# A transformer-style block on eight cores: down-projection units alternated with gate/up units, pool tails given out over more groups

### What is the reference?

```python
h = rmsnorm(x, norm1_g)
proj = h @ w_in                       # 2048 -> 8192
b_a, c_a, v_a, v_b, g_a, g_b = jnp.split(proj, splits, axis=-1)
u = causal_depthwise_conv(c_a * v_a, conv_w, conv_b)      # kernel of 3 tokens
y_a = (b_a * u) @ w_a_out
p = multiscale_pool(v_b)              # mean over the last 2, 4, 8, 16 tokens (one window per 256 channels), minus the token
y_b = jnp.einsum("bsgc,gcd->bsgd", p, w_pool).reshape(B, S, D_MODEL) * pool_scale
x = x + (sigmoid(g_a + gb_a) * y_a + sigmoid(g_b + gb_b) * y_b) @ w_o
h2 = rmsnorm(x, norm2_g)
x = x + (silu(h2 @ w_ffn_gate) * (h2 @ w_ffn_up)) @ w_ffn_down   # 2048 -> 5632 -> 2048
return rmsnorm(x, final_g)
```

### What does the change do?

The unit list puts, for chunks 1 to 4, each `dn` unit behind one of the first four `ff` units of the next chunk. Both chunks' operands are then alive together, so four tiles are added to the five places (a sixth, partial place: four operands there, the three sums elsewhere), and a table says which chunk uses which place. The sums of the second pair of each interleaved chunk can be formed only once the chunk before has been read, so they go to the queue behind the last `dn` unit. The pool tails go to a queue of their own, `slow`, which is drained by a share at each step of the next three groups (two after the last `vb` unit). Small tensors move into the arena to make room.

```diff
     for c in range(NCH):
-        if c + 1 < NCH:
-            units.append(("ff", c + 1, 0))
-        units += [("dn" if c + 1 < NCH else "dl", c, u) for u in range(8 // dn_groups(c))]
-        if c + 1 < NCH:
-            units += [("ff", c + 1, f) for f in range(1, CHUNKS[c + 1])]
+        nd = 8 // dn_groups(c)
+        if c + 1 == NCH:
+            units += [("dl", c, u) for u in range(nd)]
+        elif c == 0:
+            units += [("ff", 1, 0)] + [("dn", 0, u) for u in range(nd)]
+            units += [("ff", 1, f) for f in range(1, CHUNKS[1])]
+        else:
+            for u in range(nd):
+                units += [("ff", c + 1, u), ("dn", c, u)]
+            units += [("ff", c + 1, f) for f in range(nd, CHUNKS[c + 1])]
     return units
...
-        arena = sb("arena", [128, 204 * KB], F32)
+        arena = sb("arena", [128, 207 * KB], F32)
...
-        r_act = [{k: res("act%d%s" % (i, k)) for k in HB} for i in range(5)]
+        r_act = [{k: res("act%d%s" % (i, k)) for k in HB} for i in range(6)]
...
-        def actv(slot, op):
-            return ba(120 + 7 * slot + AO[op], 512)
+        XA = {"11": 155, "12": 204, "21": 205, "22": 206}
+        XA["s3"], XA["s7"] = XA["12"], XA["21"]
+        ACT_PLACE = {0: [(3, 3), (4, 4)], 1: [(0, 0), (1, 1), (2, 2), (3, 3)], 2: [(4, 4), (5, 0), (1, 1), (2, 2)],
+                     3: [(3, 3), (0, 0), (4, 4), (1, 1)], 4: [(2, 2), (5, 3), (0, 0), (4, 4)],
+                     5: [(1, 1), (3, 3), (2, 2), (0, 0)]}
+
+        def actv(pd, op):
+            q = pd[1] if op in ("s4", "s1", "s6") else pd[0]
+            return ba(XA[op] if q == 5 else 120 + 7 * q + AO[op], 512)
...
             queue = deque()
+            slow = deque()
+            slowleft = {"n": 0}
...
                     pump(-(-len(queue) // (7 - s + 7 * left)))
+                    for _ in range(-(-len(slow) // max(1, 7 * slowleft["n"] - s))):
+                        slow.popleft()()
+                slowleft["n"] -= 1
                 return urg[6]
...
-            def pool_tail(j, s, g):
+            def pool_tail(j, s, g, queue=queue):
...
-                    urg[6].append(lambda idx=idx: pool_tail(2 * idx, 0, idx))
-                    urg[6].append(lambda idx=idx: pool_tail(2 * idx + 1, 1, idx))
+                    def tails(idx=idx):
+                        pool_tail(2 * idx, 0, idx, slow)
+                        pool_tail(2 * idx + 1, 1, idx, slow)
+                        slowleft["n"] = 3 if idx < 3 else 2
+                    urg[6].append(tails)
...
-            def act_sums(slot, odd):
-                for i in ((0, 1, 3, 4) if odd else (2,)):
+            def act_sums(slot, odd, part=None):
+                for i in ((0, 1, 3, 4) if part is None else ((0, 1), (3, 4))[part // 2]) if odd else (2,):
...
-                    if c != last_c:
+                    if c != last_c and (c == 1 or f // 2 != 1):
                         urg[6].append(lambda slot=slot, odd=odd: act_sums(slot, odd))
...
                     urg = residual(par, bk, j)
                     carry = run_group(prods, urg, carry, left=ng - 1 - g)
+                if u[2] == 3 and c + 1 != last_c:
+                    late = ACT_PLACE[c + 1][1]
+                    queue.append(lambda late=late: act_sums(late, False))
+                    for q in range(0, 4, 2):
+                        queue.append(lambda late=late, q=q: act_sums(late, True, q))
                 issue()
```

More of the change, by code:

```diff
@@ L289, in build_nc @@
         ab = arena[:, :].bitcast(BF16)
+        small = 204 * KB
+        halo = ab[:, 2 * small:2 * small + 256]
+        cnt_sb = arena[:, small + 128:small + 192]
+        inv_sb = arena[:, small + 192:small + 256]
+        rh, pos_sb, tmp16, hc16 = [arena[:, small + 256 + 16 * q:small + 272 + 16 * q] for q in range(4)]
+        ones = arena[:, small + 512:small + 640]
         def fa(kb, n, o=0):
@@ L338, in build_nc @@
         S2 = fa(152, 1024).rearrange("p (h t) -> p h t", h=2)
-        SF = fa(120, 1024).rearrange("p (h t) -> p h t", h=2)
+        SF = fa(148, 1024).rearrange("p (h t) -> p h t", h=2)
+        ones_f = fa(152, 128)
         hTh = halo[:, :].rearrange("p (k t) -> p k t", t=16)
@@ L348, in build_nc @@
         R = {nm: res(nm) for nm in ["prm", "ones", "pos", "cnt", "inv", "tmp16", "hc16", "halo", "xh", "sqh", "rh",
-                                    "P1", "P2", "bu", "warm"]}
+                                    "P1", "P2", "bu", "warm", "ones_f"]}
         r_pl = [res("pl%d" % i) for i in range(2)]
@@ L384, in build_nc @@
         AO = {"11": 0, "12": 1, "21": 2, "22": 3, "s4": 4, "s1": 5, "s6": 6, "s3": 1, "s7": 2}
-        def actv(slot, op):
-            return ba(120 + 7 * slot + AO[op], 512)
+        XA = {"11": 155, "12": 204, "21": 205, "22": 206}
[6 more added lines that the diff above has]
+            return ba(XA[op] if q == 5 else 120 + 7 * q + AO[op], 512)
+        RA = {pd: {op: r_act[pd[1] if op in ("s4", "s1", "s6") else pd[0]][op] for op in AO}
+              for v in ACT_PLACE.values() for pd in v}
         def program():
@@ L563, in program @@
             issue()
+            fin = {"on": False}
             def ones_mm(out, rhs, start, stop, reads, writes):
-                em.op("pe", lambda e: e.matmul(out, ones[:, :], rhs, start=start, stop=stop, skip_group_check=True),
-                      [R["ones"]] + reads, writes)
+                o_, r_ = (ones, R["ones"]) if not fin["on"] else (ones_f, R["ones_f"])
+                em.op("pe", lambda e: e.matmul(out, o_, rhs, start=start, stop=stop, skip_group_check=True), [r_] + reads,
+                      writes)
             def rstd(dst, src, rsrc, rdst):
@@ L1085, in scale2 @@
                         [r_x1[h][b], r_bank[6 + h], R["prm"]], [r_N[k][kk]])
-            slot_of = lambda p: (p + 3) % 5
             for i in range(5):
@@ L1095, in plain1 @@
                 tt(tS[p], bank(Bu), S2[:, 0, :], ALU.mult, [r_bank[Bu], r_S[0]], [r_tS[p]])
-                sl = slot_of(f // 2)
+                sl = ACT_PLACE[0][f // 2]
                 o = "11" if f % 2 == 0 else "21"
-                tt(actv(sl, o), tS[p], tD[p], ALU.mult, [r_tS[p], r_tD[p]], [r_act[sl][o]])
+                tt(actv(sl, o), tS[p], tD[p], ALU.mult, [r_tS[p], r_tD[p]], [RA[sl][o]])
             def plain2(f, h, Bg, Bu, p):
                 func(tS[p], bank(Bg), AF.Silu, [r_bank[Bg]], [r_tS[p]])
-                sl = slot_of(f // 2)
+                sl = ACT_PLACE[0][f // 2]
                 o = ("1" if f % 2 == 0 else "2") + str(h + 1)
-                tt(actv(sl, o), bank(Bu), tS[p], ALU.mult, [r_bank[Bu], r_tS[p]], [r_act[sl][o]])
+                tt(actv(sl, o), bank(Bu), tS[p], ALU.mult, [r_bank[Bu], r_tS[p]], [RA[sl][o]])
             def nmv(h):
@@ L1126, in program @@
                 em.hand(r_act[4][k_], r_S)
+            em.hand([r_act[5][o] for o in ("11", "12", "21", "22")],
+                    r_S + [R[o] for o in ("halo", "cnt", "inv", "rh", "pos", "tmp16", "hc16", "ones")])
             plain2(0, 1, 4, 5, 0)
@@ L1146, in program @@
             pump(2)
-            def act_sums(slot, odd):
-                for i in ((0, 1, 3, 4) if odd else (2,)):
+            def act_sums(slot, odd, part=None):
+                for i in ((0, 1, 3, 4) if part is None else ((0, 1), (3, 4))[part // 2]) if odd else (2,):
                     name, a, c, op = BSPEC[i]
-                    ra = r_act[slot]
+                    ra = RA[slot]
                     tt(actv(slot, name), actv(slot, a), actv(slot, c), op, [ra[a], ra[c]], [ra[name]])
@@ L1158, in dn_plain @@
                 w = ba(RAW[rsl(n)], 4096).rearrange("p (e q g k d) -> p e q g k d", e=2, q=2, g=4, k=2)
-                slots = [slot_of(0), slot_of(1)]
+                slots = ACT_PLACE[0]
                 rr = list(rawq(n).values())
@@ L1174, in f @@
                         return ins
-                    rd = [r_act[s][o] for s in slots for o in ("11", "12", "21", "22")]
+                    rd = [RA[s][o] for s in slots for o in ("11", "12", "21", "22")]
                     em.op("pe", f, rr + rd, [r_bank[B], r_bank[B + 1]])
@@ L1195, in program @@
                     f = u[2]
-                    slot = slot_of(pair0[c] + f // 2)
+                    slot = ACT_PLACE[c][f // 2]
                     odd = f % 2 == 1
@@ L1224, in program @@
                 ng, n2 = dn_groups(c), CHUNKS[c] // 2
-                slots = [slot_of(pair0[c] + k) for k in range(n2)]
+                slots = ACT_PLACE[c]
                 for g in range(ng):
@@ L1229, in program @@
                     prods = products(n, g * n2, n2, bk, lambda bn, k: actv(slots[k], bn),
-                                     lambda bn: [r_act[s][bn] for s in slots])
+                                     lambda bn: [RA[s][bn] for s in slots])
                     urg = residual(par, bk, j)
                     carry = run_group(prods, urg, carry, left=ng - 1 - g)
+                if u[2] == 3 and c + 1 != last_c:
```

(9 more changed lines are left out.)

### What does the profiler show before the change?

How to read it: one execution, slowest core, us unless ns; L and a number is a source line. 1 busy time by engine, 2 the same in 40 slices (tenths; PEclk the granted TensorE clock), 3 DMA queues, 4 the chain that set the end, 5 groups by cost and what they waited for, 6 DMA issues and landing times.

```text
span 1500.1 us, 19961 instructions; the slowest of 8 cores (1495.9 to 1500.1 us)
## 1 busy us (share of the span) xinstructions
PE 1437.0 (96%) x6862; PEld 646.1 (43%) x6862; DVE 1077.0 (72%) x1673; ACT 290.5 (19%) x475; POOL 276.7 (18%) x288
## 2 busy tenths in 40 slices
PE   8899999899999999999999999999999999999993
PEld 3444444344444444444444344434443444344441
DVE  4877878666667778665767986688768877886454
ACT  3511101212222223330011011101110111011143
POOL 0300000000000036620000320032003200320065
PEclk9999999999999999999999999999999999999997
DMA  9735435254555486544444444444443444344425
GB/s 236 163 60 88 79 57 96 45 96 79 83 85 91 74 228 137 93 76 84 81 89 85 82 80 92 85 78 80 91 89 74 78 93 92 75 79 92 88 57 204
DMA packets 26163, 143.04 MB, mean 95 GB/s; under 512 B 3024, under 2 KB 3280, under 8 KB 11472
## 3 DMA queue, kind: packets, MB, share of 16 engines
q0 software_dynamic: 17568, 116.40, 43.3%
q1 hardware_dynamic: 8496, 25.37, 5.0%
HBM read 249.77 MB, written 8.39 MB: 172 GB/s over the span
## 4 chain that ended last, share of the span: by engine, by line
PE 87%; issue 4%; DVE 4%; ACT 2%; POOL 2%; DMA 1%; POOLq 0%; DVEq 0%; SPq 0%; ACTq 0%
PE ps L416 73%; PE ps L619 8%; DVE arena L397 3%; PE ps L1256 2%; PE ps L1171 2%; POOL arena L397 2%; PE ps L566 1%; ACT arena L407 1%; DMA arena<-x_t 1%; DVE arena L403 0%; PE ps L590 0%; ACT ps L407 0%; ACT L407 0%; POOLq L251 0%; DVEq L193 0%
## 5 line engine op out<-in xcount | busy, mean ns | idle before, releaser
L416 PE MATMUL ps<-arena 128*128 128x512 bf16 x5360 | 1173.0, 381 | 29.3 <-DVE arena L397 27.9
L416 PEld LDWEIGHTS ps<-arena 128*128 128x128 bf16 x5360 | 522.1, 98 | 676.5 <-issue 63.7
L397 DVE TENSOR_TENSOR arena<-ps,arena 128x512 f32<-128x512 f32 (+2 forms) x660 | 451.3, 699 | 272.2 <-PE ps L416 197.0
L397 DVE TENSOR_TENSOR arena<-arena 128x1024 bf16<-128x1024 bf16 (+7 forms) x721 | 486.5, 709 | 22.3 <-ACT arena L407 9.0
L397 POOL TENSOR_TENSOR arena<-arena 128x512 f32<-128x512 f32 (+1 forms) x162 | 211.1, 1315 | 222.8 <-DVE arena L397 163.5
L437 POOL DMA_DIRECT2D arena<-wpack x105 | 57.1, 544 | 816.6 <-PE ps L416 530.8
L400 ACT COPY arena<-ps 128x512 f32<-128x512 f32 (+1 forms) x134 | 74.1, 560 | 434.5 <-PE ps L416 347.8
L619 PE MATMUL ps<-arena 128*128 128x512 bf16 x640 | 141.9, 381 | 4.5 <-DVE arena L657 2.2
L407 ACT ACTIVATE arena<-arena 128x512 f32<-128x512 f32 (+1 forms) x139 | 85.6, 625 | 244.9 <-DVE arena L397 203.1
L397 DVE TENSOR_TENSOR arena<-arena,ps 128x512 f32<-128x512 f32 x106 | 72.5, 684 | 69.4 <-PE ps L416 69.4
L619 PEld LDWEIGHTS ps<-arena 128*128 128x128 bf16 x640 | 62.4, 98 | 84.9 <-issue 13.6
(11 more groups left out here) (28 smaller groups left out, 103.2 us busy)
## 6 DMA issues: line engine op xcount, KB each, us to landing
arena<-wpack POOLq DMA_DIRECT2D x106, 1024.0 KB, 8.6
arena<-x_t SPq DMA_DIRECT2D x8, 1024.0 KB, 15.1
arena<-x_t SPq DMA_DIRECT2D x16, 512.0 KB, 14.1
out<-arena SPq DMA_DIRECT2D x32, 256.0 KB, 3.3
arena<-wpack POOLq DMA_DIRECT2D x16, 320.0 KB, 4.1
arena<-x_t SPq DMA_DIRECT2D x1, 128.0 KB, 2.5
prm<-sparams SPq DMA_DIRECT2D x1, 64.0 KB, 2.6
pos_sb<-pos SPq DMA_DIRECT2D x1, 8.0 KB, 12.2
```

The source lines that it names most:

```text
L397: em.op(eng, lambda e: e.tensor_tensor(out=out, in0=a, in1=b, op=op), reads, writes)
L416: ins = e.matmul(out, lhs(k), rhs(k), start=(start and k == 0), stop=(k == n - 1), skip_group_check=True)
```

### How fast was the old version?

| quantity | value |
|---|---|
| time, median of 3 runs | 1501.57 us |
| profiled execution, its own time | 1501.68 us |
| span of the profiled core in it | 1500.1 us |
| TensorE matmul (PE) busy | 1437.0 us, 96% |
| VectorE (DVE) busy | 1077.0 us, 72% |
| ScalarE (ACT) busy | 290.5 us, 19% |
| GpSimd (POOL) busy | 276.7 us, 18% |
| matmuls of the seven-product groups (line 416) | 5360, 1173.0 us busy, 29.3 us idle before them, 27.9 us of it waiting for DVE |
| chain that ended last | PE 87%, issue 4%, DVE 4%, ACT 2%, POOL 2%, DMA 1% |

### What was expected?

The prediction took PE to bound the kernel, with the change acting only where PE waits for VectorE (DVE). Its terms summed as 1501.6 + 12 - 8 = 1505.6 us; predicted 1505 us, range 1491 to 1515.

### Faster or slower?

Run time stayed within half a per cent, up by 0.45%.

The changed kernel is slower by 0.45%: ratio 1.0045, 95% interval 1.0023 to 1.0067, which on 1501.6 us is 6.8 us more (3.5 to 10.1). In some executions one die shows a lower granted clock, and the ratio leaves these out; the other 16 of the changed kernel lie between 1507.9 and 1511.4 us, the other 10 of the kernel before between 1500.0 and 1502.6 us. The predicted 1505 us forecast 3.4 us more, and called it no change.

A forecast was written before the change was run, and what follows sets the result against it.

The forecast's parts named there:

- no change: Whole kernel: verdict on the predicted 1505 us, within 2% of the time before, chance 0.95.
- the larger carry of a gate/up unit: Start of a down unit behind gate/up: VectorE still has three combining steps and a sum; PE loses 1.9 us, not 0.8.
- Its term for the alternation: Down units, now each behind a gate/up unit: more PE waits for VectorE, 3 x 3.5 + 1.8 = 12 us more.
- nothing piles up over four down units in a row: Down units before the change: VectorE clears its backlog in each unit's second group, leaving nothing for alternation to relieve.
- the netting of the two terms: Whole kernel: 12 us more for alternation and 8 us less for pool tails, 1501.6 + 12 - 8 = 1505.6 us.
- the one for the pool tails: Behind the last two `vb` units: spreading the tails cuts PE idle time and lower-clock time, 8 us less.
- 15.5 us of idle time and lower clock: Behind the last two `vb` units: PE idle 3.0 and 5.5 us, plus up to 7.0 us given to 1.2 GHz.
- a share rounded up: Pool tails: one tail step goes with every product step, so seven of eight or ten still fall into the first group.
- The half: Pool tails: only half of the 15.5 us taken as gain, 8 us, because VectorE stays overfull in the first group.
- the slow case at 1533 us: Interleaved down units: carries delay every step of the 16 by 2 us more than counted; chance of slower 0.02.
- the 16.4 us of waits in the down units: Faster case: alternation removes all these `dn` waits and the tails give all 15.5 us, 1470 us; chance of faster 0.03.
- clear its backlog in the second group of each down unit: Second of a down unit's two groups: VectorE catches up there, so waits do not accumulate over four units.

### Why was the prediction right in its mechanism and wrong in its verdict?

**The main cause.** Putting each down unit behind a gate/up unit made the kernel slower: with the alternation alone it took 12.2 us more (ratio 1.0081, 1.0066 to 1.0096). A down unit combines two groups of seven products in the matmul time of one gate/up unit and also forms the weight sums of the next unit, so VectorE has almost no room left in it (busy 11.58 and 11.90 us of the 12.50 us windows there). When it follows a gate/up unit it inherits three or more combining steps; behind another down unit it inherits one. Before, 4 of these 16 down units paid for that, after it all 16 did: matmul waits for VectorE in the down part went from 15.2 to 27.4 us. With the weight sums left out of these units, and nothing else changed, 2.1 us of these waits remained and the kernel took 33 us less than the changed one. The change was slower by less than the 12.2 us (6.8 us, 3.5 to 10.1) because giving the pool tails out over more groups took 6.2 us back.

**What held.** The prediction said that each down unit would now start behind the larger carry of a gate/up unit, and priced it from the profile before: 1.9, 2.9 and twice 1.5 us for the four down units of a chunk, 1.4 us where there are no operand sums. Measured were 1.92, 2.72, 1.39 and 1.39 us. Its term for the alternation was 12 us more, and 12.2 us were measured (10 to 14 us by the interval). That the two agree to 0.2 us is partly luck. Prices read from listed waits leave out 0.16 us at each of them, and before the change also a shorter stall in each later down unit (its 56 matmuls between two waits lasted 12.52 us, where 104 in one piece took 22.61 us, by which 56 take 12.2 us). These two omissions largely cancel; by the starts of the matmuls the alternation made the down part 13.2 us longer (618.1 to 631.3 us). Its claim that nothing piles up over four down units in a row also held: before, each of the later ones waits the same 0.66 us, so there was no backlog for a gate/up unit in between to relieve.

**What failed.** The step that failed is the netting of the two terms at the end: 12 us more and 8 us less were added to +4 us, and that was called "no change". The term that was mis-sized is the one for the pool tails. It was 8 us less, taken as half of 15.5 us of idle time and lower clock; with the tails alone changed the kernel took 6.2 us less (ratio 0.9959, 0.9944 to 0.9974). That interval (3.9 to 8.4 us) does not exclude 8 us by itself, but the matmul starts in that part show 6.2 us too (683.5 to 677.3 us). The reason for taking less than all was sound: a share rounded up gives one step to every product, so most still fall into the first group. The half itself was a guess, and drained in truly equal shares the tails gave 10.5 us, not 15.5. With the measured terms the sum is 12.2 - 6.2 = 6 us more, and 6.8 us (3.5 to 10.1) were measured, clear of zero. The interval is 3.3 us wide to either side, so even the forecast 4 us would have been just outside it, and should have been given as slightly slower.

Two side sums of the prediction do not come out either: the slow case at 1533 us is 16 units times 2 us on top of the time before, without the prediction's own +12 and -8 us (with them 1538 us), and the 16.4 us of waits in the down units are 16.7 us by its own terms. The forecast rests on neither.

**What the prediction did not see.** It had VectorE clear its backlog in the second group of each down unit, and described the order of the work at the unit's start: combining steps, then weight sums, while the matmuls wait. That left open whether the order or the amount makes the waits. With the weight sums held back four steps, the kernel took the same time as the changed one (ratio 1.0045), with one wait of 1.8 to 1.95 us in the unit's second group in place of three at its start. So the second group has no room to spare either: which of these steps do the work mattered little, and its amount decided.

**What stays open.** Whether alternation pays once work can really be moved from down to gate/up units was not tried. In this kernel the weight sums of a unit are formed in the unit before it, so every down unit forms those of its successor, whichever that is.

### What carries over to other kernels?

Interleaving a stage in which a helper engine is full with one in which it has room did not help here, because no work moved from the full one to the other. Look at what crosses each border (carried combining steps, preparation of the next unit): here each border with a gate/up unit brought the full unit more work, and the change quadrupled such borders. When two terms of a forecast nearly cancel, give the difference its sign, and compare it with what the runs can resolve. To tell "badly placed" from "too much", move the suspect work once and leave it out once; and when a share of a queue is rounded up, count how soon it is empty.

### What did the runs show of the hardware?

A VectorE sum of two 128x1024 bf16 operands, which takes 0.68 us in other places, took 1.15 us in the changed kernel while a GpSimd instruction ran, and the GpSimd instruction 1.57 instead of 1.27 us; a VectorE step with one operand in PSUM still took 0.68 us beside it. Timeline of the changed kernel:

```profile
851.62 1.57 POOL L411 TENSOR_TENSOR arena<-arena 128x512 f32<-128x512 f32 x1 [4.28 <-DVE arena L411]
851.99 0.68 DVE L411 TENSOR_TENSOR arena<-ps,arena 128x512 f32<-128x512 f32 x1
852.59 1.15 DVE L411 TENSOR_TENSOR arena<-arena 128x1024 bf16<-128x1024 bf16 x1
```

So the two engines' busy shares (71% and 18%) do not say how much work one can take over from the other: moving a product from VectorE to GpSimd in ten units made the down part 2.8 us longer (632.1 to 634.9 us).

The granted clock did not follow the length of a wait alone. Two waits of 1.90 us, at 851.62 and 1006.00 us, stand in the same place of the same pattern: the window around the first shows 1.00, the one around the second 0.86, part of it at 1.2 GHz (the clock is the last column but two):

```profile
850.00:862.50 12.50, 10.06 (x46) 4.29 (x47) 11.58 (x19) 0.59 (x1) 5.79 (x5) 1.00 0.38 75
...
1000.00:1012.50 12.50, 10.18 (x39) 3.79 (x38) 10.99 (x19) 1.54 (x3) 3.37 (x3) 0.86 0.45 84
```

By that mean the lower clock would cost (1 - 0.86) x 12.5 = 1.75 us. In the timeline it cost 1.07 us: the next 104 matmuls took 23.68 instead of 22.61 us, while a slower piece before them was made up for by a shorter wait (0.24 instead of 0.65 us).

```profile
1006.00 1.02 PE L430 MATMUL ps<-arena 128*128 128x512 bf16 x4 [1.90 <-DVE arena L411]
1007.20 1.43 PE L430 MATMUL ps<-arena 128*128 128x512 bf16 x4 [0.18 <-DVE arena L411]
1008.88 23.68 PE L430 MATMUL ps<-arena 128*128 128x512 bf16 x104 [0.24 <-DVE arena L411]
```

On core 1 of the same execution the same stretch, with the same wait of 1.90 us at 1003.77 us, shows no such drop (the 104 matmuls took 22.61 us). What decided between them stays open.
